# Row numbers per head in the expert layer of a hybrid encoder: gathers start after two heads' picks

### What is the reference?

```python
def chunk(xc):                                   # 128 positions
    q = (xc @ w_query).reshape(128, 8, 2, 64)
    sc = einsum('chpd,hpkd->chpk', q, sub_keys)
    s1, i1 = top_k(sc[:, :, 0], 16)
    s2, i2 = top_k(sc[:, :, 1], 16)
    cand_s = s1[..., :, None] + s2[..., None, :]          # 16 x 16 candidates
    top_s, pos = top_k(cand_s, 16)
    idx = take_along_axis(i1 * 128 + i2, pos)             # 8 x 16 experts per position
    gate = softmax(top_s)
    act = gelu(einsum('chkd,cd->chk', expert_u[idx], xc))
    return einsum('chk,chkd->cd', gate * act, expert_v[idx])
x = x + chunk(rms_norm(x, norm_ffn))
```

### What does the change do?

Row numbers are made head by head; heads 2k and 2k+1 fill steps 16k to 16k+15 of the first set, and its gathers start when the first two heads are through. 4 serves come after `find(1, 4)`, ahead of the scaling of hT; 3 more after each of `find(1, 5..7)`, and 3 instead of 2 after each `find(0, h)`. The first set's `h_wide` is made in the query loop from the unscaled hT, with the RMS factor applied as it is copied out; hT is then scaled only in its first 192 columns. 46 steps instead of 36 are served before the gates, and the gathers' pace in the V tiles is 7 per 8 tiles instead of 15 per 16.

```diff
-ORDER = ((0, 0, 0, 64), (0, 1, 0, 28), (1, 0, 0, 32), (0, 1, 28, 46), (2, 0, 0, 8), (0, 1, 46, 64), (1, 1, 0, 32),
+ORDER = ((0, 0, 0, 64), (0, 1, 0, 38), (1, 0, 0, 32), (0, 1, 38, 50), (2, 0, 0, 8), (0, 1, 50, 64), (1, 1, 0, 32),
-BEFORE, SHARE_0_AT = 36, 32
-WIDEN_0, EXPS_1, EXPS_0, SMALL_TILE, WEIGH_0, WIDEN_1 = 2, 16, FIRST - 8, 44, 93, 104
+EARLY_FINDS, EARLY_SERVES, BETWEEN = 5, 4, 3
+BEFORE, SHARE_0_AT = 46, 41
+WEIGH_0_TILE = FIRST + SIZES[0] - BEFORE + 1
+EXPS_1, EXPS_0, SMALL_TILE, WEIGH_0, WIDEN_1 = 16, FIRST - 8, 44, WEIGH_0_TILE, 104
-PACE = (15, 16)
+PACE = (7, 8)
+        wide_bank = lambda s, g: (6 if s else 4) + g % 2
...
                 def gather(n):
                     s, table, step = SERVES[n]
+                    if s == 0 and table == 0 and step % TOPK == 0:
+                        pool.wait_ge(rows_ready, 4 * (step // TOPK + 1))
...
-                pool.wait_ge(rows_ready, 4)
                 for n in range(rows_ahead(0)):
                     gather(n)
...
                 for h in range(PEER_H):
                     pe.wait_ge(query["w_in"][h % WRING], 16 * (h // WRING + 1))
                     query_products(nc, query, bank, hT, h, 0 if h else 12, KT).then_inc(q_mm, 1)
+                    if 1 <= h <= 4:
+                        widen(0, h - 1)
...
                 for j in range(TILES):
-                    if 0 <= j - WIDEN_0 < 4:
-                        widen(0, j - WIDEN_0)
...
                 def widened(s, g):
...
-                    A.copy(h_wide[:, g * GW:g * GW + GW], bank[:, 6 + g % 2, :]).then_inc(wide_out, 1)
+                    A.activation(h_wide[:, g * GW:g * GW + GW], bank[:, wide_bank(s, g), :], ACT.Copy,
+                                 scale=1.0 if s else rms_lanes[:, 0:1]).then_inc(wide_out, 1)
...
-                def rows_of():
-                    do(V.tensor_scalar(half_on[:], layer_base[:], 0.5, None, ALU.add), wait=False)
-                    do(V.scalar_tensor_tensor(rows_f[:], picks[:, 1, 0], float(KEYS), picks[:, 1, 1], ALU.mult, ALU.add))
-                    flat = rows_f[:].rearrange("p h k -> p (h k)")
+                def rows_of(h):
+                    k, q = divmod(h, 2)
+                    steps = slice(TOPK * k, TOPK * k + TOPK)
+                    do(V.scalar_tensor_tensor(rows_f[:, h], picks[:, 1, 0, h], float(KEYS), picks[:, 1, 1, h], ALU.mult,
+                                              ALU.add))
                     for half, base in enumerate((layer_base, half_on)):
-                        for q in range(2):
-                            V.tensor_scalar(rows_half[lane(0, q), half, :], flat[own(0), 64 * q:64 * q + 64], base[own(0), :],
-                                            2.0, ALU.add, ALU.mult).then_inc(rows_ready, 1)
+                        V.tensor_scalar(rows_half[lane(0, q), half, steps], rows_f[own(0), h], base[own(0), :], 2.0, ALU.add,
+                                        ALU.mult).then_inc(rows_ready, 1)
...
                 for h in range(PEER_H):
                     find(1, h)
-                    if h == 4:
+                    rows_of(h)
+                    if h == EARLY_FINDS - 1:
+                        n = serve_some(EARLY_SERVES)
                         dve.wait_ge(rms_mm, 1)
                         dve.wait_ge(q_mm, PEER_H)
                         for g in range(4):
-                            do(V.tensor_tensor(hT[g], hT[g], bank[:, 7, 0:SEQ].unsqueeze(1).to_broadcast([P, 4, SEQ]),
+                            dense = hT[g][:, :, 0:SEQ - SIZES[0]]
+                            do(V.tensor_tensor(dense, dense,
+                                               bank[:, 7, 0:SEQ - SIZES[0]].unsqueeze(1).to_broadcast([P, 4, SEQ - SIZES[0]]),
                                                ALU.mult), h_scaled, wait=False)
+                    if h >= EARLY_FINDS:
+                        n = serve_some(BETWEEN)
                 over_best(1)
-                rows_of()
+                whole_rows_of()
                 for h in range(PEER_H):
                     find(0, h)
                     if h == 3:
                         share(1)
                         shares_of()
-                    for n in range(2 * h, 2 * h + 2):
-                        serve(n)
+                    n = serve_some(BETWEEN)
                 over_best(0)
-                for n in range(2 * PEER_H, SHARE_0_AT):
-                    serve(n)
+                n = serve_some(SHARE_0_AT - n)
```

More of the change, by code:

```diff
@@ L1753, in experts @@
         rows = sb(st, "ex_rows", [P, SPARSE], U32)
+        rms_lanes, rms_spread, rows_whole = sb(st, "ex_rms_lanes", [P, 1]), sem("ex_rms_spread"), sem("ex_rows_whole")
         half_on = sb(st, "ex_half_on", [P, 1])
@@ L1807, in gather @@
                     s, table, step = SERVES[n]
+                    if s == 0 and table == 0 and step % TOPK == 0:
+                        pool.wait_ge(rows_ready, 4 * (step // TOPK + 1))
                     if n == rows_ahead(0):
-                        pool.wait_ge(rows_ready, 4 + 2 + 4)
+                        pool.wait_ge(rows_whole, 2 + 4)
                     if s == 2 and table == 0 and step == 0:
-                        pool.wait_ge(rows_ready, 4 + 2 + 4 + 1)
+                        pool.wait_ge(rows_whole, 2 + 4 + 1)
                     if n >= RING:
@@ L1858, in scores, with widen @@
                     mm.then_inc(score_mm, 1)
+                def widen(s, g):
+                    pe.wait_ge(four_ready, 4 * s + g + 1)
+                    if g >= 2:
+                        pe.wait_ge(wide_out, 4 * s + g - 1)
+                    elif s == 1:
+                        pe.wait_ge(*((picks_out, 1), (wide_out, 4))[g])
+                    elif s == 2:
+                        pe.wait_ge(wide_out, 7 + g)
+                    for k in range(4):
+                        mm = tr(bank[:, wide_bank(s, g), k * P:k * P + P], four[:, k, :], c("ident"))
+                    mm.then_inc(wide_mm, 1)
                 for h in range(PEER_H):
@@ L1875, in tile @@
                         pe.wait_ge(tile_out, j - len(A_BANKS) + 1)
-                    elif j == 2:
+                    elif j < 2:
+                        pe.wait_ge(wide_out, 3 + j)
+                    else:
                         pe.wait_ge(score_out, TB * PEER_H)
@@ L1893, in gates @@
                     mm.then_inc(gates_mm, 1)
[L1895 to L1906, removed]
                 def fold(s, n):
@@ L1919, in _ @@
                 for j in range(TILES):
-                    if 0 <= j - WIDEN_0 < 4:
-                        widen(0, j - WIDEN_0)
                     if j == FIRST - 2:
                         pe.wait_ge(picks_ready, TB)
-                        pe.wait_ge(wide_out, 3)
                         if SMALL:
@@ L1989, in scores_out, with four_times, widened @@
                                      scale=query["rms"][:, 2, b:b + 1]).then_inc(score_out, 1)
+                def four_times(s, g):
+                    size = SIZES[s]
+                    a = SEQ - SET_AT[s] - size
+                    A.copy(four[:].rearrange("p k (q s) -> p k q s", s=size),
+                           hT[g][:, :, a:a + size].unsqueeze(2).to_broadcast([P, 4, P // size, size])).then_inc(four_ready, 1)
+                def widened(s, g):
+                    if s and g == 0:
+                        act.wait_ge(dots_ready, s)
+                    if s == 0 and g == 0:
+                        act.wait_ge(rms_spread, 2)
+                    act.wait_ge(wide_mm, 4 * s + g + 1)
+                    A.activation(h_wide[:, g * GW:g * GW + GW], bank[:, wide_bank(s, g), :], ACT.Copy,
+                                 scale=1.0 if s else rms_lanes[:, 0:1]).then_inc(wide_out, 1)
+                    if g < 3:
+                        four_times(s, g + 1)
+                four_times(0, 0)
                 for h in range(PEER_H):
@@ L1993, in _ @@
                     A.copy(qT[:, h % 2, :], bank[:, h % 2, 0:SEQ]).then_inc(q_out, 1)
+                    if 1 <= h <= 4:
+                        widened(0, h - 1)
                     if h != 1:
@@ L2013, in exps @@
                                  ACT.Exp).then_inc(exp_ready, 1)
[L2015 to L2024, removed]
-                    A.copy(h_wide[:, g * GW:g * GW + GW], bank[:, 6 + g % 2, :]).then_inc(wide_out, 1)
-                    if g < 3:
-                        four_times(s, g + 1)
                 def weigh(s):
@@ L2047, in _ @@
                         A.copy(W[:, j:TILES, GROUP * g:GROUP * g + GROUP], src[:, j:TILES, :]).then_inc(gates_put, 1)
[L2048 to L2054, removed]
+                    if j == WIDEN_1 - 1:
+                        act.wait_ge(h_scaled, 4)
+                        four_times(1, 0)
+                    if 0 <= j - WIDEN_1 < 4:
+                        widened(1, j - WIDEN_1)
                     tile(j)
@@ L2124, in rows_of, with lanes_of, whole_rows_of @@
+                def lanes_of(s, q, dst, src):
+                    if s:
```

(28 more changed lines are left out.)

### Where does the old version spend its time?

How to read it: one execution, slowest core, us unless ns; L and a number is a source line. 1 busy time by engine, 2 the same in 40 slices (tenths; PEclk the granted TensorE clock), 3 DMA queues, 4 the chain that set the end, 5 groups by cost and what they waited for, 6 DMA issues and landing times. The chain is left out here.

```text
span 3651.5 us, 63184 instructions
## 1 busy us (share of the span) xinstructions
PE 3544.0 (97%) x26568; PEld 3262.1 (89%) x26568; DVE 2423.2 (66%) x4155; ACT 425.8 (12%) x1016; POOL 1246.7 (34%) x956
## 2 busy tenths in 40 slices
PE   7999999999999999999979999999999999999998
PEld 6778885999999999999967788859999999999998
DVE  7986853894698555455479868538936985554554
ACT  1014311110111000000010143111101110000000
POOL 3520000033333365555336100001333333656764
PEclk9999999999999999999999999999999999999999
DMA  5341114599999999999744401146999999999996
GB/s 173 126 145 39 36 59 121 205 407 413 405 413 413 394 401 393 394 389 390 294 139 138 147 25 41 59 128 227 408 414 397 414 409 394 411 398 395 402 386 263
DMA packets 316856, 1023.04 MB, mean 280 GB/s; under 512 B 60407, under 2 KB 171383, under 8 KB 231607
## 3 DMA queue, kind: packets, MB, share of 16 engines
q0 software_dynamic: 123264, 616.47, 42.4%
q1 hardware_dynamic: 193312, 402.53, 30.1%
HBM read 1105.05 MB, written 2.10 MB: 303 GB/s over the span
## 5 line engine op out<-in xcount | busy, mean ns | idle before, releaser
L1961 PEld LDWEIGHTS bank<-ex_W,ex_tile 128*128 128x128 f32 x8192 | 1061.1, 190 | 33.9 <-DMA ex_tile<-in_peer_v,ex_wanted 26.5
L1961 PE MATMUL bank<-ex_W,ex_tile 128*128 128x152 f32 x8192 | 1075.0, 293 | 16.3 <-DMA ex_tile<-in_peer_v,ex_wanted 15.8
L1882 PE MATMUL bank<-ycT,ex_tile 128*128 128x152 f32 x8192 | 1075.7, 293 | 0.0
L1882 PEld LDWEIGHTS bank<-ycT,ex_tile 128*128 128x128 f32 x8192 | 1063.3, 190 | 0.6
L1821 POOL DMA_INDIRECT ex_row<-in_peer_u,ex_rows_half x256 | 269.5, 1053 | 1496.0 <-DVE ex_rows L2126 507.7
L2182 DVE CUSTOM_DVE_ANT_0 ex_row<-ex_row,ex_h_wide 128x2048 f32<-128x2048 f32 x208 | 476.4, 2293 | 346.7 <-DMA ex_row<-in_peer_u,ex_rows_half 173.1
L2190 DVE SCALAR_TENSOR_TENSOR ex_sums<-ex_row,ex_weight,ex_sums 128x2048 f32<-128x2048 f32 x140 | 329.2, 2352 | 277.1 <-DMA ex_row<-in_peer_v,ex_rows 193.9
L1832 POOL DMA_INDIRECT ex_tile<-in_peer_v,ex_wanted x256 | 420.9, 1644 | 218.1 <-PE bank L1961 160.5
L480 PE MATMUL pj_bank<-pj_hT,pj_piece 128*128 128x256 f32 x2048 | 455.2, 382 | 4.2 <-DVE pj_hT L833 4.2
L480 PEld LDWEIGHTS pj_bank<-pj_hT,pj_piece 128*128 128x128 f32 x2048 | 388.1, 191 | 70.2 <-issue 14.0
L2190 DVE SCALAR_TENSOR_TENSOR ex_h_wide<-ex_row,ex_weight,ex_h_wide 128x2048 f32<-128x2048 f32 x62 | 145.9, 2353 | 133.6 <-DMA ex_row<-in_peer_v,ex_rows 133.6
(11 more groups left out here) (412 smaller groups left out, 3414.9 us busy)
## 6 DMA issues: line engine op xcount, KB each, us to landing
ex_tile<-in_peer_uT SPq DMA_DIRECT2D x256, 1024.0 KB, 8.6
pj_piece<-in_w_in SPq DMA_DIRECT2D x32, 2048.0 KB, 8.9
arena<-in_w_out SPq DMA_DIRECT2D x20, 1024.0 KB, 5.1
query_w<-in_peer_w_query SPq DMA_DIRECT2D x16, 1024.0 KB, 6.3
rw_low_rank<-in_w_out SPq DMA_DIRECT2D x12, 512.0 KB, 3.5
ex_row<-in_peer_u,ex_rows_half POOLq DMA_INDIRECT x256, 11.3
ex_tile<-in_peer_v,ex_wanted POOLq DMA_INDIRECT x256, 10.0
rw_chunk<-in_w_out SPq DMA_DIRECT2D x6, 512.0 KB, 3.9
```

The costliest lines, as they stand in the source:

```text
L1882: mm = mmul(o, ring[:, j % SLOTS, k * P:k * P + P], hT[k // 4][:, k % 4, 0:DENSE], start=(k == 0), stop=(k == KT - 1))
L1961: mm = mmul(bank[:, at_, lo:lo + DENSE], ring[:, i % SLOTS, m * P:m * P + P], W[:, j, :], start=(j == 0 and m % 3 == 0), stop=(j == TILES ...
```

### How fast was the old version?

| | |
|---|---|
| median of 3 runs | 3666.21 us (3663.05 to 3668.19) |
| the profiled execution's own time, and its span | 3653.3 us, 3651.5 us |
| TensorE (matmul) busy | 3544.0 us, 97% of the span |
| VectorE busy | 2423.2 us, 66% |
| GpSimd busy | 1246.7 us, 34% |
| granted TensorE clock, mean | 0.995 |
| DMA | 1023.04 MB, mean 280 GB/s |

### What happened to the run time?

Change in run time: +1.7%.

The changed kernel takes 3727.04 us (3722.29 to 3734.13, 4 runs) against 3666.97 us before: a ratio of 1.0169, 95% interval [1.0153, 1.0185], slower by 60 us. The profiled execution took 3722.29 us, its span is 3720.5 us, the mean granted TensorE clock 0.985 (0.995 before). The two profiled executions lie further apart than the medians, 69.0 us by their spans (3720.5 and 3651.5 us): that of the kernel before, with 3653.3 us, was faster than all its runs.

The account below looks back on a forecast made before the run. The prediction took TensorE as the bound, at 97% of the span. A loss of 30 us at the front minus 21 us gained from shorter waits gave +9 us, 3675 us, with a range of 3648 to 3696 us.

Parts of the forecast that it names:

- TensorE bounds the stage: In the experts' stage TensorE is busy 97% of the span, and waits only for late expert_v tiles and one-hots.
- its named waits: TensorE's waits over both layers: 15.8 us for late expert_v tiles and 8.7 us for one-hots, 24.5 us together.
- about 16 us of the V tiles' waits: With DMA full there, ten rows more before tile 64 remove most of the 15.8 us of waits for expert_v tiles.
- The front: Between fifth search and scaling of hT, four serves move tile 0 from 688.3 to about 706 us; some 15 us per layer.
- the fourth row: Gathered at about 691 us once the first serve frees its place, there at about 703 us, served by 706 us.
- The front's loss as a term of the sum: The later start of tile 0 was counted in full as TensorE's loss, 30 us in all.
- Some 5 us of waits for one-hots and of tiles that come late: In the experts' stage, some 5 us less waiting for one-hots and late tiles, counted as a gain.
- the four widenings: Moved out of the tile loop to before tile 0, 0.60 us each, 2.4 us in all, taken as neutral.
- The sum: Over the whole kernel, 30 us lost minus 21 us gained: +9 us, 3675 us.
- The way to the faster side that was named: Fourth row lands in 6 us, DMA relief speeds other tiles: 10 us lost per layer before tile 0, 30 back, 3652 us.

### Why was the prediction wrong?

The main cause of the 60 us is one that the prediction did not have: VectorE, now ahead of the tiles, waits for TensorE at four fixed points. The sums of the first set are folded by TensorE at tiles 92, 94, 102 and 104 of `peer_v` and added by VectorE ahead of serves 180, 182, 189 and 191. The change serves ten more steps before tile 64 and left these numbers alone: the gather of step 180, by the program at tile 93.9 of `peer_v` before, comes at tile 89.1. So VectorE, which came to the first addition 8.2 us after the fold was done, now comes 12.03 us too early and waits. While it stands there no ring place is freed, and GpSimd, which issues row gathers and `peer_v` tiles from one program, holds the tiles back too. With the four additions put 4 serves later alone, the kernel took 3682.06 us instead of 3727.04 us, and the ratio to the kernel before fell from 1.0169 to 1.0061: about two thirds of the loss.

Point by point:

- **TensorE bounds the stage, and its named waits are nearly all that can be won.** The first half held. Of the second the runs show more than was named: with the four additions put 4 serves later alone, the `peer_v` stage took 1078.0 us over both layers instead of 1098.6 us before, 20.6 us less. TensorE's idle time there fell from 14 to 3 us; its matmuls were busy for 1075 us instead of 1084 us at a granted clock of 1.00 both times, and why is not shown.
- **"Gained: about 16 us of the V tiles' waits".** This is the step that failed. It took the relief from DMA load alone and did not ask what a VectorE that runs ahead meets next. In the changed kernel the tile loop waited 16.7 us for `peer_v` tiles, and TensorE another 21.0 us for such tiles at the folds, against 15.8 us before. The relief was there, but under a new loss more than twice its size: 1125.6 us in the changed kernel minus 1078.0 with the additions later is 47.6 us. Some 31 us of these are idle time of TensorE (34 against 3 us); the rest is matmul time (1092 against 1075 us), at a mean granted clock of 0.98 instead of 1.00 in that stage.
- **The front: four serves ahead of the scaling of hT hold tile 0 back, some 15 us per layer.** The mechanism was right and the size near it: tile 0 waited 12.64 and 12.63 us, and the stretch up to it grew by 25.4 us over both layers where 30 us were forecast. The serve of the fourth row began 11.0 us after the first serve (694.37 minus 683.38 us), where 14 us were forecast for the row. TensorE's clock took some of that back: after the idle time it was granted at 0.50, that is 1.2 GHz, until 702 us, some 4 us after tile 0 began.
- **The front's loss as a term of the sum.** It is one only if nothing later waits for the same engine. With the four serves moved behind the scaling alone, tile 0 started at once and the kernel still took 3727.26 us: TensorE waited 12.5 us for the picks at tile 62 instead. The picks come behind 41 serves; up to there VectorE's serves with their gathers are the longer path. With the counts of the kernel before (36 steps ahead of the gates, the old pace and order) the same move gave 30 us (3680.16 to 3649.98 us). So the 12.6 us at the front and the added serves are two causes, either of which holds TensorE back alone up to the gates.
- **"Some 5 us of waits for one-hots and of tiles that come late" gained.** The other way: the waits for one-hots rose from 8.7 to 17.1 us. VectorE has ten serves more before the first one-hots, and that weighs more than the 12.6 us by which TensorE starts its tiles later: with the counts of before and the serves still ahead of the scaling this wait was 0.4 us. The stage of the `peer_u` tiles and gates grew by 19.1 us over both layers, although the four widenings (2.4 us per layer by their rows) have left it. The longer wait for one-hots is 8.4 us of that; the granted clock was lower behind the waits (0.50 at the start of tile 0, 0.85 from 959 to 977 us), and how the rest is made up is not shown.

The sum went wrong in this: +9 us was forecast; the medians show +60 us, and the experts' stage of the two profiled executions +71.5 us: +25.4 at the front (30 forecast), +19.1 in the `peer_u` tiles and gates (5 forecast as a gain), +27.0 in the `peer_v` tiles (16 forecast as a gain). The way to the faster side that was named, a fourth row that lands in 6 us and more relief of the tiles, came about in its first part only: the serve of that row began 5.4 us after its second issue did (694.37 minus 689.00 us), but the front still cost 12.7 us per layer and not 10, and 30 us did not come back.

Open: with the counts of before and the serves behind the scaling, the medians show 0.4% gained, some 11 us (3661.20 to 3649.98 us), the traces only 5.5 us in the experts' stage (2252.4 to 2246.9 us; the waits for one-hots alone fell from 8.7 to 3.1 us). The two traces cannot show the rest, as their spans are equal (3651.4 and 3651.5 us): the profiled execution of that kernel was the slowest of its six, with 3653.26 us, that of the kernel before faster than all its runs. The 46 steps with the additions later and the serves behind the scaling together, and other numbers of steps with them, were not tried.

### What carries over to other kernels?

When work is moved ahead, list every point at which two engines meet by a fixed step number, and compute anew which of them comes first; a meeting that was free before becomes a wait for whoever now runs ahead. Where one engine's program issues transfers for two streams, a stop in one stream starves the other, so the wait shows up at a third engine under another name: here as a late `peer_v` tile, while the DMA was busy only 0.84 of the time from 1600 to 1700 us, against 0.98 with the additions later. And before a wait is counted as a loss, look whether the next wait for the same engine would only take it over.

### What did the runs show of the hardware that was not expected?

A gather's issue on GpSimd takes 0.94 us alone, but is held when it begins while a serve runs on VectorE. In the changed kernel (GpSimd's timeline):

```profile
661.10 0.94 POOL L1827 DMA_INDIRECT ex_row<-in_peer_u,ex_rows_half  x1 [0.30 <-issue]
685.95 2.74 POOL L1827 DMA_INDIRECT ex_row<-in_peer_u,ex_rows_half  x1 [23.92 <-DVE ex_dot L2202]
689.00 1.91 POOL L1827 DMA_INDIRECT ex_row<-in_peer_u,ex_rows_half  x1 [0.30 <-issue]
...
697.78 0.94 POOL L1827 DMA_INDIRECT ex_row<-in_peer_u,ex_rows_half  x1 [0.31 <-issue]
699.02 0.94 POOL L1827 DMA_INDIRECT ex_row<-in_peer_u,ex_rows_half  x1 [0.30 <-issue]
```

The serves beside the two long issues began at 685.60 and 687.81 us, took 2.29 us each and so end at 687.89 and 690.10 us; these issues end at 688.69 and 690.91 us, each 0.8 us after the end of a serve. An issue of 3.01 us near tile 92 of `peer_v` ends at 1675.62 us, 0.82 us after the two serves that end at 1674.80 us. The issues at 697.78 and 699.02 us took 0.94 us each, though VectorE was busy with the scaling of hT from 696.59 us for 3.54 us; that reads one input from SBUF and one from PSUM, where a serve reads a row and `h_wide` or a row and a sum, both in SBUF. So serves that run back to back lengthen the very gathers they wait for: from the kernel before to the changed one the mean issue rose from 1053 to 1170 ns for the `peer_u` half rows and from 1057 to 1291 ns for the `peer_v` rows. The Trainium skill (GPSIMD Engine Reference, Specifications) states that GpSimd shares its SBUF interfaces with VectorE and contends with VectorE instructions that have two SBUF inputs. The trace agrees: the held issues end 0.8 us after such a serve, and those beside the scaling are not held.

The granted clock of TensorE fell to half during the wait at the front, from 1.00 to 0.50 (2.4 to 1.2 GHz), and came back only some 4 us after tile 0 had begun. Stretches of the changed kernel (columns: stretch, its length, busy us and count of PE, PEld, DVE, ACT and POOL, granted clock, DMA share, GB/s):

```profile
684.00:690.00 6.00, 0.71 (x8) 0.55 (x8) 6.00 (x5) 2.31 (x4) 3.75 (x2) 0.86 0.11 16
690.00:702.00 12.00, 4.31 (x17) 4.34 (x18) 7.59 (x17) 0.00 (x0) 8.13 (x7) 0.50 0.88 289
702.00:720.00 18.00, 18.00 (x142) 18.00 (x141) 17.18 (x51) 1.19 (x4) 6.54 (x5) 1.00 0.72 261
```

In the 4.31 us that TensorE worked at 0.50 it made 17 matmul records; the 18 us after hold 142, 34 in the same time. By an estimate from these rows, half of the 4.31 us, this wait so cost some 2 us on top of itself.
